# Two chained blocks on one core: a moved bias chain, later side work, paired rotations, and transfers moved to ScalarE's queue

### What is the reference?

```python
def even_layer(x, mem_n, ...):
    proj = rms_norm(x, norm_w) @ w_in
    sc_b, sc_c, sc_v, sc_z, ssd_z, ssd_xbc, ssd_dt, mq, mz = split(proj)
    y_a = sc_b * causal_depthwise_conv(sc_c * sc_v, sc_conv_w) * silu(sc_z)
    xbc = silu(causal_depthwise_conv(ssd_xbc, ssd_conv_w) + ssd_conv_b)
    y_b = ssd_chunked(...) ; y_b = group_rms_norm(y_b * silu(ssd_z)) * ssd_norm_w
    y_m = memory_attention(mq, mem_n, w_mk, w_mv) * silu(mz)
    return x + concat(y_a, y_b, y_m) @ w_out

def odd_layer(x, mem_n, positions, ...):
    c_q, c_kv, k_r, z_c, mq, mz = split(rms_norm(x, norm_w) @ w_in)
    q, kv = rms_norm(c_q) @ w_uq, rms_norm(c_kv) @ w_ukv       # 16 heads
    q_rope, k_rope = rope(q[..., 128:192]), rope(k_r)          # 64 wide, k_rope shared
    y_c = causal_block_attention([q_nope, q_rope], [k_nope, k_rope], v) * silu(z_c)
    y_m = memory_attention(mq, mem_n, w_mk, w_mv) * silu(mz)
    return x + concat(y_c, y_m) @ w_out
```

### What does the change do?

- GpSimd issues the bias chain (`d_e`, `d_skew`, `bias`) and the load of `p` after the four stores of `d_mem` and `norm(1)`, no longer ahead of them; ScalarE's squares of `x` move to units 0, 1, 5 and 6 of the fourth block.
- In the scan's stage the finished group is turned ahead of units 3 and 6 (1 and 4 for the last group), no longer 2 and 4, with ScalarE's and VectorE's part one unit behind TensorE's; the tanh and silu come one unit later.
- The memory heads of the even layer begin at unit 6, no longer 4, and the short convolution's pieces come one to three units later.
- The columns of `w_uq` are reordered, so that the 64 rotated columns of two heads stand side by side; they are loaded, rotated and transposed for two heads at once. The rotated key is kept twice, once in either half of the partitions, the other half zero.
- The last four units wait one by one. `gain` and four of the eight output stores go by ScalarE's queue, and six warming matmuls at the start become four.

```diff
-AHEAD = 6
+AHEAD = 4
 ...
         for b in range(2):
             load_tile(x_v, At(b), b, [(squared, b + 3)])
+        for b in range(4):
+            store_tile(halves(d_mem), At(b), b % 2, sums_out, B0["mem"] + b + 3)
+            if b < 2:
+                load_tile(x_v, At(b + 2), b, [(squared, b + 5)])
+        norm(1)
         pool.dma_start(pl_row[:, :, :], halves(io["p"])).then_inc(late_in, 16)
-
         pool.wait_ge(e_built, 3)
         pool.dma_start(d_e[:, 0:H3], e_rows[:, :]).then_inc(bias_in, 16)
 ...
         pool.memset(bias[0:CHUNK, :, H3 - CHUNK:H3], NEG).then_inc(bias_ready, 1)
-        for b in range(4):
-            store_tile(halves(d_mem), At(b), b % 2, sums_out, B0["mem"] + b + 3)
-            if b < 2:
-                load_tile(x_v, At(b + 2), b, [(squared, b + 5)])
-        norm(1)
 ...
         def last_units(u, src, chunk, bank):
-            for n in range(SPLIT_T):
-                pe.wait_ge(lo_ready, u + n + 1 + RING)
             for t in range(TH):
                 for n in range(SPLIT_T):
+                    if t == 0:
+                        pe.wait_ge(lo_ready, u + n + 1 + RING)
 ...
-            pair_of("ein", 2, i, 1, 8, x3_t, 0, lambda p: mem_job(0, At(0, i, 1), p - 4))
+            pair_of("ein", 2, i, 1, 8, x3_t, 0, lambda p: mem_job(0, At(0, i, 1), p - 6))
 ...
         def turn_group(p, n):
             for h in range(2):
-                if p == 2 + 2 * h:
+                if p == (3 if n < 3 else 1) + 3 * h:
 ...
         def low_group(p, n):
             for h in range(2):
-                if p == 2 + 2 * h:
+                if p == (3 if n < 3 else 1) + 3 * h + 1:
 ...
-                    for t in range(TH):
-                        mm = nc.tensor.transpose(turn[1][:, t * P:(t + 1) * P], lq[J % 3][:, t, 64:192],
-                                                 ident[:, :])
-                    mm.then_inc(l_qr_ps, 1)
+                    if J % 2 == 0:
+                        for t in range(TH):
+                            mm = nc.tensor.transpose(turn[1][:, t * P:(t + 1) * P], lrope[J // 2 % 2][:, t, :],
+                                                     ident[:, :])
+                        mm.then_inc(l_qr_ps, 1)
 ...
-                        mm = nc.tensor.matmul(out, q_r[:, qw], kr_t[:, kw], start=False, stop=True)
+                        mm = nc.tensor.matmul(out, q_r[:, qw], kr_t[:, s, kw], start=False, stop=True)
 ...
+        act.dma_start(gain[:, 0:122], io["gain_cols"]).then_inc(act_moved, 16)
 ...
+            for b in range(2, 4):
+                act.wait_ge(fin_act, 2 * t + b - 1)
+                act.dma_start(halves(io["out"])[:, t, b * NBW:(b + 1) * NBW], res[:, b, t, :]).then_inc(act_moved, 16)
```

More of the change, by code:

```diff
@@ L213, in program @@
     ybuf, = row_of(WD, ("ybuf", [P, TH, D], F32))
-    (kr, cosn, sinn, ang, ang2, ang3, lz0, lz1, lp0, lp1, lpt0, lpt1, kr_t) = row_of(
+    (kr, cosn, sinn, ang, ang2, ang3, lz0, lz1, lp0, lp1, lpt0, lpt1) = row_of(
         WD + 73 * K, ("kr", [P, TH, 64], F32), ("cosn", [P, TH, 64], F32), ("sinn", [P, TH, 64], F32),
@@ L217, in program @@
         ("lz0", [P, H3], F32), ("lz1", [P, H3], F32), ("lp0", [P, H3], F32), ("lp1", [P, H3], F32),
-        ("lpt0", [P, H3], F32), ("lpt1", [P, H3], F32), ("kr_t", [P, TOK], F32))
+        ("lpt0", [P, H3], F32), ("lpt1", [P, H3], F32))
     lz, lp, lpt = (lz0, lz1), (lp0, lp1), (lpt0, lpt1)
-    kr_pad = place("kr_pad", [P, TH, P], F32, WD + 76 * K)
-    lq0, lq1, lkv0, lkv1, lqk0, lqk1 = row_of(
-        XT + 3 * K, ("lq0", [P, TH, 192], F32), ("lq1", [P, TH, 192], F32),
+    kr_pad = place("kr_pad", [P, TH, 192], F32, WD + 76 * K)
+    kr_t = place("kr_t", [P, 2, TOK], F32, END + 16 * K)
+    lq0, lq1, lrope0, lkv0, lkv1, lqk0, lqk1 = row_of(
+        XT + 3 * K, ("lq0", [P, TH, P], F32), ("lq1", [P, TH, P], F32), ("lrope0", [P, TH, P], F32),
         ("lkv0", [P, TH, 256], F32), ("lkv1", [P, TH, 256], F32),
         ("lqk0", [P, 2 * TOK], F32), ("lqk1", [P, 2 * TOK], F32))
-    lq2 = place("lq2", [P, TH, 192], F32, XT + 14 * K)
+    lq2 = place("lq2", [P, TH, P], F32, XT + 14 * K)
+    lrope = (lrope0, place("lrope1", [P, TH, P], F32, WD + 74 * K + 512))
     lkv2 = place("lkv2", [P, TH, 256], F32, WD + 86 * K)
@@ L229, in program @@
         WD + 60 * K, ("lr0", [P, TOK], F32), ("lr1", [P, TOK], F32),
-        ("lsm", [P, 16], F32), ("rswap", [P, TH, 64], F32))
+        ("lsm", [P, 16], F32), ("rswap", [P, TH, P], F32))
     lr = (lr0, lr1)
@@ L272, in program @@
     x_in = sem("x_in")
+    act_moved = sem("act_moved")
     turned = sem("turned")
@@ L380, in _ @@
         for t in range(TH):
-            for b in (0, 2, 1, 3):
-                s_ = fin_ready if b < 2 else fin_act
-                sp.wait_ge(s_, 2 * t + b % 2 + 1)
+            for b in range(2):
+                sp.wait_ge(fin_ready, 2 * t + b + 1)
                 sp.dma_start(out_v[:, t, b * NBW:(b + 1) * NBW], res[:, b, t, :]).then_inc(fin_out, 16)
-        sp.wait_ge(fin_out, 16 * 8)
+        sp.wait_ge(fin_out, 16 * 4)
+        sp.wait_ge(act_moved, 16 * 5)
     @block.gpsimd
@@ L405, in all_stored @@
                 pool.wait_ge(tile_moved[s], 16 * (count + 1))
-        pool.dma_start(gain[:, 0:122], io["gain_cols"]).then_inc(tile_moved[0], 16)
+        pool.dma_start(posi[:, :], io["positions"]).then_inc(tile_moved[0], 16)
         pool.memset(ident[:, :], 0.0).then_inc(zeroed, 1)
@@ L420, in _ @@
         pool.dma_start(inv[:, :], io["inv"].partition_broadcast(P)).then_inc(small_in, 16)
-        pool.dma_start(posi[:, :], io["positions"]).then_inc(small_in, 16)
         pool.memset(tri[:, :], 1.0).then_inc(mask_ready, 1)
@@ L663, in load_latent @@
                 pool.wait_ge(l_y_ps, J)
-            pool.dma_start(lq[s][:, :, :], q_v[:, :, 192 * J:192 * (J + 1)]).then_inc(at_loaded[s], 16)
+            if J % 2 == 0:
+                j = J // 2
+                if j:
+                    pool.wait_ge(at_loaded[3], AT_LOADS + 16 * j)
+                pool.dma_start(lrope[j % 2][:, :, :], q_v[:, :, 2048 + P * j:2048 + P * (j + 1)])\
+                    .then_inc(at_loaded[3], 16)
+            pool.dma_start(lq[s][:, :, :], q_v[:, :, P * J:P * (J + 1)]).then_inc(at_loaded[s], 16)
             pool.dma_start(lkv[s][:, :, :], kv_v[:, :, 256 * J:256 * (J + 1)]).then_inc(at_loaded[s], 16)
@@ L676, in _ @@
             store_block(kv_v, "ukv", b, 0, At(b), b % 2)
-            if b == 3:
+            if b == 2:
                 for s in range(2):
@@ L1036, in short @@
         def short(p, j):
-            if p == 6 + 7 * j:
+            if p == 8 + 7 * j:
                 if j:
@@ L1104, in omem_beside @@
                 pe.wait_ge(r_kr, 1)
-                for t in range(TH):
-                    mm = nc.tensor.transpose(ps_s[:, t * P:(t + 1) * P], kr_pad[:, t, :], ident[:, :])
+                for a in range(2):
+                    at = 64 * (1 - a)
+                    for t in range(TH):
+                        mm = nc.tensor.transpose(ps_s[:, (a * TH + t) * P:(a * TH + t + 1) * P],
+                                                 kr_pad[:, t, at:at + P], ident[:, :])
                 mm.then_inc(pe_once, 1)
@@ L1135, in latent_heads @@
                     pe.wait_ge(at_loaded[J % 3], AT_LOADS + 32 * (J // 3 + 1))
-                    pe.wait_ge(l_rot, J + 1)
+                    if J % 2 == 0:
+                        pe.wait_ge(l_rot, J // 2 + 1)
                     pe.wait_ge(l_pt, J + 1)
@@ L1145, in latent_heads @@
                     mm.then_inc(l_qk_ps, 1)
-                    for t in range(TH):
-                        mm = nc.tensor.transpose(turn[1][:, t * P:(t + 1) * P], lq[J % 3][:, t, 64:192],
-                                                 ident[:, :])
-                    mm.then_inc(l_qr_ps, 1)
+                    if J % 2 == 0:
+                        for t in range(TH):
+                            mm = nc.tensor.transpose(turn[1][:, t * P:(t + 1) * P], lrope[J // 2 % 2][:, t, :],
+                                                     ident[:, :])
+                        mm.then_inc(l_qr_ps, 1)
                 if q == 1:
                     pe.wait_ge(l_qk, J + 1)
-                    pe.wait_ge(l_qr, J + 1)
+                    pe.wait_ge(l_qr, J // 2 + 1)
                     pe.wait_ge(l_z, J + 1)
-                    q_n, k_n, q_r = lqk[s][:, 0:TOK], lqk[s][:, TOK:2 * TOK], lr[s]
+                    q_n, k_n, q_r = lqk[s][:, 0:TOK], lqk[s][:, TOK:2 * TOK], lr[J // 2 % 2]
                     for out, qw, kw in ((ps_s[:, 0:P], slice(0, P), slice(0, P)),
@@ L1161, in latent_heads @@
                     pe.wait_ge(l_exp, J + 1)
-                    pe.wait_ge(l_qr, min(J + 2, 16))
+                    pe.wait_ge(l_qr, min((J + 1) // 2 + 1, 8))
                     for c in range(3):
@@ L1292, in beside_mem @@
                 x_high(k)
-            if (b, k) in ((2, 6), (2, 7), (3, 3), (3, 4)):
-                n = ((2, 6), (2, 7), (3, 3), (3, 4)).index((b, k))
```

(59 more changed lines are left out.)

### What does the profiler show before the change?

One profiled execution on the slowest core, in us unless ns is written; L12 is line 12 of the kernel. 1 busy time (PEld: TensorE's weight loads), 2 busy tenths in 40 slices (PEclk: granted clock), 3 DMA queues, 4 the chain that ended last, 5 costly groups with the idle time before them and its releaser, 6 DMA issues.

```text
span 2757.1 us, 36301 instructions
## 1 busy us (share of the span) xinstructions
PE 2701.6 (98%) x12481; PEld 2245.9 (81%) x12481; DVE 1528.9 (55%) x1866; ACT 1348.6 (49%) x1777; POOL 197.9 (7%) x282
## 2 busy tenths in 40 slices
PE   9799999999999999999999999999999999999998
PEld 7588888888888888888888887887777889888886
DVE  6344455566555555554444654446777755546754
ACT  6344455654444444444444554445455445555543
POOL 2100011100000000000000001101100000121100
PEclk9899999999999999999999999999999999999999
DMA  8766666666655555556666766666666666675564
GB/s 304 244 213 218 220 217 216 202 221 229 225 198 183 195 189 187 190 187 206 206 206 206 246 212 207 219 199 238 202 203 221 236 208 218 220 268 200 174 212 151
DMA packets 161506, 585.48 MB, mean 212 GB/s; under 512 B 18944, under 2 KB 18992, under 8 KB 160640
## 3 DMA queue, kind: packets, MB, share of 16 engines
q1 hardware_dynamic: 134208, 486.07, 53.4%
q0 software_dynamic: 27200, 98.05, 10.7%
HBM read 542.06 MB, written 43.56 MB: 212 GB/s over the span
## 4 chain that ended last, share of the span: by engine, by line
PE 90%; DVE 3%; DMA 3%; ACT 2%; issue 1%; POOL 0%; ACTq 0%; POOLq 0%; DVEq 0%; SPq 0%
PE acc L711 28%; PE acc L713 28%; PE acc L712 28%; DVE cv L2096 1%; PE turn L744 1%; DVE w_lo L1698 1%; ACT w_hi L1214 1%; DMA raw<-stream 1%; PE turn L1010 1%; DVE dec L2071 0%; DMA d_skew<-d_e 0%; DMA m_qkv<-d_mem 0%; PE ps_s L1157 0%; PE ps_s L1158 0%; ACT cv L1503 0%
## 5 line engine op out<-in xcount | busy, mean ns | idle before, releaser
L1698 DVE TENSOR_TENSOR w_lo<-raw,w_hi 128x1024 fp32r<-128x1024 f32 x919 | 1120.9, 1224 | 972.5 <-ACT w_hi L1214 965.1
L1214 ACT ACTIVATE w_hi<-raw 128x1024 fp32r<-128x1024 f32 x919 | 966.7, 1059 | 912.8 <-PE acc L713 882.7
L711 PE MATMUL acc<-w_hi,x_t_hi 128*128 128x512 f32 (+1 forms) x2400 | 954.8, 398 | 1.7 <-DVE w_lo L1698 1.7
L713 PE MATMUL acc<-w_hi,x_t_lo 128*128 128x512 f32 (+1 forms) x2400 | 935.5, 390 | 0.0
L712 PE MATMUL acc<-w_lo,x_t_hi 128*128 128x512 f32 (+1 forms) x2400 | 934.3, 389 | 0.0
L711 PEld LDWEIGHTS acc<-w_hi,x_t_hi 128*128 128x128 f32 x2400 | 452.4, 189 | 92.8 <-DVE w_lo L1698 3.2
L713 PEld LDWEIGHTS acc<-w_hi,x_t_lo 128*128 128x128 f32 x2400 | 451.7, 188 | 93.5
L712 PEld LDWEIGHTS acc<-w_lo,x_t_hi 128*128 128x128 f32 x2400 | 452.5, 189 | 90.4 <-issue 1.9
L711 PE MATMUL acc<-w_hi,ff_t_hi 128*128 128x512 f32 x352 | 137.3, 390 | 0.0
L713 PE MATMUL acc<-w_hi,ff_t_lo 128*128 128x512 f32 x352 | 137.0, 389 | 0.0
L712 PE MATMUL acc<-w_lo,ff_t_hi 128*128 128x512 f32 x352 | 136.9, 389 | 0.0
(11 more groups left out here) (390 smaller groups left out, 2646.5 us busy)
## 6 DMA issues: line engine op xcount, KB each, us to landing
raw<-stream SPq DMA_DIRECT2D x919, 512.0 KB, 4.2
d_in<-tile POOLq DMA_DIRECT2D x20, 512.0 KB, 3.6
d_ev<-tile POOLq DMA_DIRECT2D x20, 512.0 KB, 3.7
d_x<-tile POOLq DMA_DIRECT2D x16, 512.0 KB, 4.8
xin<-d_x POOLq DMA_DIRECT2D x16, 512.0 KB, 7.2
qkv<-d_in POOLq DMA_DIRECT2D x32, 192.0 KB, 3.7
xin<-x POOLq DMA_DIRECT2D x8, 512.0 KB, 7.1
gates<-d_in POOLq DMA_DIRECT2D x8, 512.0 KB, 5.7
```

The lines of the kernel that those rows point to most:

```text
L711: nc.tensor.matmul(out, a_hi, w_hi[:, s, w], start=first and c == 0, stop=False)
L713: mm = nc.tensor.matmul(out, a_lo, w_hi[:, s, w], start=False, stop=last and c == UCH - 1)
L1214: nc.scalar.activation(w_hi[:, u.slot, :], raw[:, u.slot, :], ACT.Copy).then_inc(hi_ready, 1)
L1698: nc.vector.tensor_tensor(w_lo[:, s, :], raw[:, s, :], w_hi[:, s, :].bitcast(F32), ALU.subtract).then_inc(lo_ready, 1)
```

### How fast was the old version?

| what | us |
|---|---|
| median of the runs (2755.48 to 2757.35) | 2756.28 |
| the profiled execution, its own time | 2758.86 |
| its span | 2757.1 |
| TensorE busy | 2701.6 (98%) |
| VectorE busy | 1528.9 (55%) |
| ScalarE busy | 1348.6 (49%) |
| GpSimd busy | 197.9 (7%) |
| ScalarE's wait for `gain` at the start | 3.12 |
| four 128x128 transposes of `yb` at L1024, to the next matmul | 0.73 |
| the last eight stores of `out`, issued by SyncE | 2746.56 to 2753.70 |

### What happened to the run time?

The edit saved 1.5% of the run time.

The kernel after takes 2714.22 us (2710.58 to 2715.58), beside 2755.89 us for the kernel before: a ratio of 0.9846, with a 95% interval of 0.9829 to 0.9863, or 41.7 us. The profiled span went from 2757.1 to 2711.4 us, 45.7 us, and TensorE's busy time in it from 2701.6 to 2690.4 us. So its idle time fell from 55.5 to 21.0 us, which is 34.5 us, and 11.2 us came off the busy time: 1.8 us are the two warming matmuls left out (5.49 to 3.69 us), and most of the rest are matmuls that no longer run at the lower clock.

A forecast was written before the change was run, and what follows sets the result against it. TensorE was taken as the bound, busy 2701.6 of 2757.1 us. Terms 19.8 + 2 + 7 + 3.8 + 4 + 2.5 + 1 + 1 = 41 us, less 3 us, gave 38 us: 2718 us, with 2709 to 2730 us for 8 times in 10.

The forecast's parts named there:

- the danger: Next projection: the bias chain holds tiles until TensorE stops again; with a late group norm, about 2768 us; chance of slower 0.02.
- The bias chain: Memory projection: moving the chain behind the second norm removes TensorE's 19.8 us wait for w_lo, plus 2 us of clock.
- The turned groups: Scan's stage: turning at units 3 and 6 gives VectorE time against three waits, 10.2 us in all; 7 us with clock.
- New short waits on `w_lo`: TensorE waits briefly on w_lo where VectorE is nearly late already; 3 us taken off the gain.
- The start: Kernel start: loading the norm weights by ScalarE's queue saves about 1 us.
- The first memory head: The first head's 2.8 us wait for m_qkv goes, and about 1 us of clock with it.
- The last units: The 2.6 us wait at L730 goes, since three units can run before the fourth is ready; 4 us with clock.
- Paired rotations: Two rotated heads in one transpose save 14 transposes at about 0.19 us each: 2.5 us.
- the forecast's price: Cost of a transpose for the rotated heads: about 0.19 us, from four turned in about 0.73 us.
- The short convolution: Running the short convolution later saves 1 us.
- The split output: Splitting the output stores gains about nothing.

### Why was the prediction right, and where its terms were off?

The main cause of the gain is the order of GpSimd's queue in the memory projection. Put alone into the kernel before, the new order saved 23.7 us, and taken alone out of the kernel after it cost 23.0 us (either figure is uncertain by about 5 us), of the 41.7 and 45.6 us that the whole change gave in two measurements. The traces agree: the attention's first product with the values starts at 399.74 us in the kernel before, and at 377.16 us with the order alone. Before, GpSimd issued the stores of the projection's tiles behind three dependent transfers of the bias and waited for each. ScalarE could not refill a tile, the weights behind it stayed unsplit, and TensorE stood for 19.8 us. The transfers themselves hold up nothing that matters when they come later: they take 30.4 us beside the next projection, with the transfer engines busy for 0.93 of the time from 104 to 130 us, and TensorE works through. The forecast had named as the danger that they would hold the first tiles of that projection until TensorE stopped again. They held the first store until 132.96 us, and TensorE has no wait from 80 to 200 us.

The forecast was 2718 us, and 2714.2 us was measured. Its terms, one by one:

- *The bias chain, 19.8 us and 2 us for the clock.* Right in mechanism and nearly in size: 21.8 us forecast, 23.0 and 23.7 us measured.
- *The turned groups, 7 us.* TensorE had waited three times for VectorE to read a finished group's first half. The mechanism was right, the size too small. In 225 us of this stage TensorE was busy for 213.13 us at a clock of 0.98 before, and for 221.33 us at 1.00 after. That is 8.2 us less idle time, and 0.02 of 213 us, about 4 us, for the clock: 12 us. With the old turns put back into the kernel after, the three waits of 3.4 us came back, two of them with the lower clock behind them, and the span grew by 9.7 us. The forecast feared that VectorE would stay late; with the halves of the first three groups turned ahead of units 3 and 6 and read at 4 and 7, where both were done at 2 and 4, TensorE waits for that reading no more.
- *New short waits on `w_lo` (the low part of a unit, which VectorE forms), 3 us taken off.* About 2 us came. Without the large wait, the one at the start and the one of the last units, there were three such waits of 1.7 us together before and nine of 3.7 us after, all in the stage above; they are already counted in the 8.2 us.
- *The start, 1 us saved.* This step failed: it looked only at the norm weights, for which ScalarE had waited 3.12 us. The first unit did start 0.67 us earlier, at 8.79 us instead of 9.46 us, and what it waits for now is the first weights, 4.80 us on their way. But the forecast left out that four warming matmuls stand in place of six. TensorE then stood idle for 2.2 us ahead of the first unit, and the clock was 0.92 from 10 to 30 us, which is 1.6 us lost. With six warming matmuls again the stretch had 1.00. So about 1 us was lost at the start, not won: the attention's first product with the values starts at 378.27 us, 1.1 us later than with the new order alone.
- *The first memory head, 3.8 us.* The wait of 2.8 us is gone, and the 20 us around it had lost 0.09 to the clock, 1.8 us, which is gone too: 4.6 us. A head of the second layer waits 0.6 us, where it waited 0.2 us.
- *The last units, 4 us.* The wait of 2.6 us is gone. The clock was 0.83 in the ten microseconds around it, 1.7 us lost, and is full there now: 4.3 us.
- *Paired rotations, 2.5 us.* The number came out by luck. The transposes of rotated queries fell from 32 to 16, and those of the key rose from 2 to 4, 14 fewer as forecast. But the forecast's price, four transposes in 0.73 us, was read behind a wait, where TensorE ran at the lower clock. At the full clock four such transposes take 0.36 us. From the first head's transposes to the last head's, with 14 fewer between them and no wait of TensorE in either kernel, it took 128.47 us before and 126.74 us after: 1.7 us, 0.12 us each. What filled the sum up was not in the forecast. Before, TensorE stood idle for 1.0 us ahead of the first head, whose rotation VectorE had finished only 0.2 us earlier, at 2495.34 us. The change also runs the first rotation earlier, at unit 13 of the stage before; it ends at 2449.85 us, 6.3 us ahead of the transposes, and that idle time is gone. No run had this part alone.
- *The short convolution, 1 us.* TensorE's idle time beside it, 1.1 us in 60 us and 0.6 us in the next 50 us, two waits for VectorE, is gone: 1.7 us.
- *The split output, about nothing.* From the last addition into the result to the end of the span there were 8.59 us before and 8.65 us after. The Trainium skill ("DMA: Bandwidth & Descriptors", section "Issuing engines are not separate DMA queues") says that issuing on several engines saves only the time to issue. The trace agrees: the last issue ended 4.57 us after that addition, earlier than the 5.19 us of before, and the end came no earlier.

The rows behind two of these terms. First the stage of the turned groups, before and after (us, then busy times with counts, granted clock, DMA share, GB/s):

```profile
1895.00:2120.00 225.00, 213.13 (x1025) 175.27 (x1023) 170.70 (x276) 116.49 (x158) 21.66 (x29) 0.98 0.62 207
```

```profile
1870.00:2095.00 225.00, 221.33 (x1068) 179.86 (x1068) 177.44 (x283) 121.94 (x165) 22.39 (x30) 1.00 0.67 221
```

Then four transposes and the matmul that follows them (start, duration, what, and the idle time before). Behind a wait, in the kernel before:

```profile
1965.26 1.09 PE L1024 MATMUL ps_y<-ident,yb 128*128 128x128 f32 x4 [3.38 <-DVE z_t_lo L2175]
...
1965.99 0.78 PE L711 MATMUL acc<-w_hi,x_t_hi 128*128 128x512 f32 x1
```

At the full clock, in the kernel after with the old turns put back:

```profile
1930.19 0.60 PE L1031 MATMUL ps_y<-ident,yb 128*128 128x128 f32 x4
...
1930.55 0.48 PE L718 MATMUL acc<-w_hi,x_t_hi 128*128 128x512 f32 x1
```

So most terms came out larger than forecast. The turns were furthest off: less the short waits they were put at 4 us, and 10 to 12 us came. The start went the other way, by 2 us. The forecast gain of 38 us lies below both measurements, 41.7 and 45.6 us, and that it is so near the first is in part luck.

### What carries over to other kernels?

An engine that issues transfers in order is a queue with customers behind it: put a chain of dependent transfers that nobody needs yet behind the stores and the small norms that other engines wait for, not behind some of them. With half of the stores moved ahead of the chain and the norm left behind it, 10.6 us of the 23.7 us were won. Read the stop from its end (which wait came last, and what stood ahead of it in that queue), since busy shares hide it: GpSimd, which held TensorE up, was busy for 7% of the span. Price an idle stretch of TensorE with the slower matmuls behind it, look at the clock again wherever warming work is removed, and before you take the price of an instruction from a row, see which clock that row had.

### What did the runs show of the hardware?

The same wait does not always cost the same. In the kernel before, the granted clock was 0.83 over the ten microseconds around each of the three waits of 3.4 us for a finished group. With the old turns put back into the kernel after, three such waits stood at like places. Around one the granted clock was 1.00, around the other two 0.83, the mean of stretches at 2.4 and 1.2 GHz. At the lower level a matmul follows the last after 0.43 us, at the full one after 0.23 us, so such a wait costs 3.4 us or about 5.1 us (0.17 of ten microseconds more). The Trainium skill ("TensorE: Matmul & The Clock Gate", section "What's actually happening") calls the lower level the default, which activity lifts. The start agrees: after four warming matmuls and an idle stretch of 2.2 us, eight matmuls of the first units ran with 0.43 us between them; after six and 1.7 us, none did.

The transfer engines can be nearly full without TensorE noticing. With two of the memory projection's four stores moved ahead of the bias chain in the kernel before, they were busy for 0.98 of the time from 62 to 80 us and 0.92 from 80 to 104 us, and TensorE was busy for all of it. ScalarE waited 6.2 us for a unit of weights in that time, which the units prepared ahead covered.
